# A sparse-expert encoder step: zero products before the first rows, the first eight experts from short lists, four v rows gathered ahead of the first dots

**Trace summary.** One profiled execution on the slowest core, in us unless ns is written; L12 is line 12 of the kernel. 1 busy time (PEld: TensorE's weight loads), 2 busy tenths in 40 slices (PEclk: granted clock), 3 DMA queues, 4 the chain that ended last, 5 costly groups with the idle time before them and its releaser, 6 DMA issues.

```text
span 1197.3 us, 11354 instructions
## 1 busy us (share of the span) xinstructions
PE 1049.2 (88%) x3313; PEld 512.7 (43%) x3313; DVE 794.1 (66%) x1941; ACT 362.9 (30%) x851; POOL 736.8 (62%) x774
## 2 busy tenths in 40 slices
PE   8999999998958988888969999997788788778886
PEld 4767565665424533433525355442223222223332
DVE  1738986999666677997546674784664664774344
ACT  2545235325232343332412224321213212222120
POOL 0003655567646677777746566776776777776774
PEclk9999999998989999999989999998999999999999
DMA  9956999899999999999999999999999999999997
GB/s 375 402 216 234 403 410 408 321 388 409 406 401 409 400 410 409 409 408 410 409 412 385 410 409 387 399 408 414 409 409 410 409 410 409 409 409 398 408 408 290
DMA packets 125629, 468.13 MB, mean 391 GB/s; under 512 B 14072, under 2 KB 17152, under 8 KB 123392
## 3 DMA queue, kind: packets, MB, share of 16 engines
q0 software_dynamic: 110592, 402.70, 85.2%
q1 hardware_dynamic: 14976, 64.70, 13.6%
HBM read 462.86 MB, written 4.42 MB: 390 GB/s over the span
## 4 chain that ended last, share of the span: by engine, by line
DMA 28%; PE 22%; DVE 15%; POOL 12%; issue 6%; ACT 1%; POOLq 0%; DVEq 0%; ACTq 0%
DMA UV<-in_p_v,EIDX 18%; PE PSUM L1964 16%; DMA UV<-in_p_u,EIDX 10%; POOL UV L579 6%; DVE UV L1461 6%; POOL UV L564 6%; PE PSUM L1743 2%; PE PSUM L1717 1%; DVE SEL L213 1%; DVE SEL L219 1%; DVE UV L215 1%; PE PSUM L1686 1%; DVE SEL L211 1%; PE PSUM L1760 1%; DVE SEL L217 1%
## 5 line engine op out<-in xcount | busy, mean ns | idle before, releaser
L1964 PE MATMUL PSUM<-UV,DIAG 128*128 128x512 f32 x1500 | 728.2, 618 | 125.7 <-DMA UV<-in_p_v,EIDX 120.9
L1461 DVE CUSTOM_DVE_ANT_0 UV<-UV,PSUM 128x1024 f32<-128x1024 f32 x384 | 464.7, 1218 | 298.7 <-DMA UV<-in_p_u,EIDX 294.5
L564 POOL DMA_INDIRECT UV<-in_p_u,EIDX x384 | 366.6, 955 | 237.7 <-DVE EIDX L1275 98.3
L1964 PEld LDWEIGHTS PSUM<-UV,DIAG 128*128 128x128 f32 x1500 | 266.4, 192 | 525.4 <-DMA UV<-in_p_v,EIDX 298.2
L579 POOL DMA_INDIRECT UV<-in_p_v,EIDX x376 | 361.1, 960 | 206.5 <-PE PSUM L1964 129.6
L996 ACT ACTIVATE DIAG<-CST,WGT 128x128 f32<-128x128 f32 x375 | 149.2, 401 | 691.0 <-PE PSUM L1964 690.3
L1544 PE MATMUL PSUM<-WR,XW 128*128 128x512 f32 (+1 forms) x128 | 50.6, 554 | 0.1
L1553 PE MATMUL PSUM<-XW,WR 128*128 128x256 f32 x192 | 42.3, 379 | 0.0
L1553 PEld LDWEIGHTS PSUM<-XW,WR 128*128 128x128 f32 x192 | 36.5, 190 | 6.8 <-issue 1.9
L1544 PEld LDWEIGHTS PSUM<-WR,XW 128*128 128x128 f32 x128 | 24.2, 190 | 25.3 <-issue 22.7
L1461 DVE DVE_READ_ACCUMULATOR2_ANT DOTS<- 128x1 f32 x384 | 31.6, 82 | 0.0
(11 more groups left out here) (286 smaller groups left out, 828.3 us busy)
## 6 DMA issues: line engine op xcount, KB each, us to landing
WR<-in_w_o SPq DMA_DIRECT2D x13, 512.0 KB, 8.1
UV<-in_p_u,EIDX POOLq DMA_INDIRECT x384, 11.1
UV<-in_p_v,EIDX POOLq DMA_INDIRECT x384, 11.0
WR<-in_p_wq SPq DMA_DIRECT2D x10, 512.0 KB, 7.3
UV<-in_w_o SPq DMA_DIRECT2D x2, 2048.0 KB, 11.8
UV<-in_p_wq SPq DMA_DIRECT2D x2, 2048.0 KB, 8.8
WR<-in_w_B SPq DMA_DIRECT2D x2, 2048.0 KB, 8.0
UV<-in_w_B SPq DMA_DIRECT2D x4, 512.0 KB, 6.6
```

The costliest lines, as they stand in the source:

```text
L564: nc.gpsimd.indirect_dma_start(UBUF[n % RU], None, a["p_u"], bass.IndirectOffsetOnAxis(EIDX[:, n:n + 1], 0)).then_inc(u_got[n % RU], 16)
L1461: v.tensor_tensor_reduce(out=row, in0=row, in1=XNP, scale=1.0, scalar=0.0, op0=ALU.mult, op1=ALU.add, accum_out=DOTS[:, i % 2, s:s + 1]).t ...
L1964: ins = mm(bank[6 + k][:, :], DIAG[:, m % ND, :], VBUF[m % RV][:, k * 512:(k + 1) * 512], start=False, stop=m % SLOTS == SLOTS - 1 or m == ...
```

**Old kernel.**

| what | value |
|---|---|
| median of 3 runs | 1198.31 us (1198.03 to 1199.46) |
| profiled execution | 1199.08 us, span 1197.3 us |
| TensorE busy, VectorE busy, GpSimd busy | 1049.2, 794.1, 736.8 us |
| HBM traffic over the span | 390 GB/s; 402.70 MB by the gathers |
| one table load of ScalarE | 1283 ns |
| DMA busy share, 92 to 96 us / 112 to 116 / 116 to 120 / 120 to 124 | 0.01 / 0.58 / 0.79 / 0.95 |
| DMA busy share, 130 to 210 us (windows of 5 or 10 us) | 0.99 to 1.06 |
| DMA busy share, 220 to 230 us | 0.70 |
| TensorE busy, 130 to 240 us | 110.00 of 110.00 us |
| issue to landing of the four quarters of the first weights (B0), median | 6.6 us |
| issue to landing of the two halves of the second (B1), median | 11.3 us |

**Task.**

```python
xn = rmsnorm(x, norm1); z = xn @ w_in                 # 1024 x 3400
a_o, state = hgrn2_scan(...)                          # 4 heads, gated recurrence
b_o = dsa_attend(...)                                 # 8 heads, top-64 / top-68 keys
h = x + concat(rmsnorm_head(a_o) * silu(a_g), b_o) @ w_o
# experts: PEER, 8 heads, 128 x 128 product keys, 16 experts per head and token
q = (rmsnorm(h) @ p_wq).reshape(n, 8, 2, 64)
s = einsum('nhcd,hckd->nhck', q, subkeys)             # 2 lists of 128 scores
sv, si = top_k(s, 16)
cand = sv[:, :, 0, :, None] + sv[:, :, 1, None, :]    # 16 x 16 sums
fv, fi = top_k(cand, 16); eidx = row * 128 + column
g = softmax(fv)
act = gelu(einsum('nd,nhkd->nhk', xn2, u[eidx]))      # u, v: 16384 x 1024
y = h + einsum('nhk,nhkd->nd', g * act, v[eidx])
```

**Change tried.** Three things are edited. At the start of TensorE's program, eight products of zeros no longer wait for the identity, and the later group of such products has two in place of four. In the choice of head 0 of tile 0, the first eight experts come from the first eight entries of both lists (64 sums) before the lists are completed to sixteen; the other eight are taken from all 256 sums as before. The v buffers are numbered from another place in UV, each early gather waits for the one query head whose weights its buffer holds, and v rows 0 to 3 are gathered right behind u rows 0 to 7. On ScalarE the silu of the gate moves behind the root for the head norm, and a small root is added ahead of the copy of the attention output.

```diff
--- before.py
+++ after.py
@@ -35,7 +35,7 @@
 PH, PK, NKEY = 8, 16, 128
 HEADS = NT * PH
 SLOTS = PH * PK
-RU, RV, ND = 8, 6, 6
+RU, RV, ND, EARLY = 8, 6, 6, 4
 
 LAGS = ((0, 28), (50, 50), (200, 45), (300, 30), (320, 30), (371, 13), (384, 13))
 
@@ -201,8 +201,8 @@
     return CHOICES[t] + (2 if h == 0 else 3 + 2 * h)
 
 
-def top16(own, v, rows, slot, pace):
-    for step in range(5):
+def top16(own, v, rows, slot, pace, steps=range(5)):
+    for step in steps:
         yield slot + step // pace
         for row, values, at in rows:
             own.caught_up(len(rows) - 1)
@@ -303,7 +303,8 @@
 
         UV = sb("UV", 4 * WCOLS)
         UBUF = [UV[:, s * D:(s + 1) * D] for s in range(RU)]
-        VBUF = [UV[:, (RU + s) * D:(RU + s + 1) * D] for s in range(RV)]
+
+        VBUF = [UV[:, (RU + (s + 4) % RV) * D:(RU + (s + 4) % RV + 1) * D] for s in range(RV)]
         SS, CAND = view(UV, (RU + RV) * D, PH, 2, NKEY), view(UV, (RU + RV) * D, PH, PK, PK)
 
         WR = sb("WR", 3 * WCOLS)
@@ -582,15 +583,22 @@
 
 
             take(pool, ("wo", 0, 1))
-            asked = 0
-            for n in range(HEADS * PK):
+            for n in range(RU):
+                if n >= 4:
+                    take(pool, ("qq", 0, n - 4))
+                gather_u(n)
+
+            for n in range(EARLY):
+                if n >= 2:
+                    take(pool, ("qq", 0, n + 2))
+                gather_v(n)
+            asked = RU
+            for n in range(EARLY, HEADS * PK):
                 while asked < min(HEADS * PK, slot_at(max(0, n - RV)) + min(n, RV) + 1):
-                    if asked == 4:
-                        take(pool, ("qq", 0, 3))
                     gather_u(asked)
                     asked += 1
-                if n == 0:
-                    take(pool, ("qq", 0, 7))
+                if n < RV:
+                    take(pool, ("qq", 0, n + 2))
                 gather_v(n)
 
         @block.scalar
@@ -949,9 +957,10 @@
             out_pt(0, 0, 0)
             out_pt(0, 1, 0)
             square_o(0)
-            copy_out(("gp", 0), SG[0], heads4, func=ACT.Silu)
+            own.done(nc.scalar.activation(SMALLC[:, 73:74], STD1[:, 0:1], ACT.Sqrt))
             copy_out(("pv", 0), MIXB, heads4)
             std_o(0)
+            copy_out(("gp", 0), SG[0], heads4, func=ACT.Silu)
 
             for t in (1, 2):
                 squares(t, X[t], XW[:, D:2 * D])
@@ -1237,17 +1246,26 @@
                 yield slot
                 stored(dve, ("se", t, h, 0))
                 stored(dve, ("se", t, h, 1))
-                yield from top16(own, v, [(SS[:, h, c, :], SV[:, c, :], SIU[:, c, :].bitcast(U32)) for c in range(2)], slot, 5)
+                lists = [(SS[:, h, c, :], SV[:, c, :], SIU[:, c, :].bitcast(U32)) for c in range(2)]
+                if (t, h) == (0, 0):
+
+                    yield from top16(own, v, lists, slot, 5, range(2))
+                    own.caught_up()
+                    own.mark(v.tensor_copy(SIF[:, :, 0:8], SIU[:, :, 0:8].bitcast(U32)))
+                    few = SCORE[:, 0:64]
+                    own.done(v.tensor_tensor(few.rearrange("p (i j) -> p i j", i=8), wide(SV[:, 0, 0:8], 2, 8), wide(SV[:, 1, 0:8], 1, 8), ALU.add))
+                    own.done(v.max(FV[:, 0:8], few))
+                    own.done(v.max_index(FI[:, 0:8].bitcast(U32), FV[:, 0:8], few))
+                    yield from decode(t, h, 0, 8, slot + 1, 3)
+                    yield from top16(own, v, lists, slot, 5, range(2, 5))
+                else:
+                    yield from top16(own, v, lists, slot, 5)
                 yield slot + 1
                 own.caught_up()
                 own.mark(v.tensor_copy(SIF, SIU.bitcast(U32)))
                 own.done(v.tensor_tensor(CAND[:, h], wide(SV[:, 0], 2, PK), wide(SV[:, 1], 1, PK), ALU.add))
                 row = CAND[:, h].rearrange("p i j -> p (i j)")
                 if (t, h) == (0, 0):
-
-                    own.done(v.max(FV[:, 0:8], row))
-                    own.done(v.max_index(FI[:, 0:8].bitcast(U32), FV[:, 0:8], row))
-                    yield from decode(t, h, 0, 8, slot + 1)
                     own.done(v.match_replace(out=row, in_to_replace=FV[:, 0:8], in_values=row, imm_value=PICKED))
                     own.done(v.max(FV[:, 8:16], row))
                     own.done(v.max_index(FI[:, 8:16].bitcast(U32), FV[:, 8:16], row))
@@ -1257,20 +1275,20 @@
                 own.caught_up()
                 yield from decode(t, h, 8 if (t, h) == (0, 0) else 0, PK, slot + 2)
 
-            def decode(t, h, lo, hi, slot):
-
-                k, n = slice(lo, hi), hi - lo
-                own.mark(v.tensor_scalar(FPART[:, 0, k].bitcast(U32), FI[:, k].bitcast(U32), 4, None, ALU.logical_shift_right))
-                own.mark(v.tensor_scalar(FPART[:, 1, k].bitcast(U32), FI[:, k].bitcast(U32), PK - 1, None, ALU.bitwise_and))
+            def decode(t, h, lo, hi, slot, bits=4):
+
+                k, n, j = slice(lo, hi), hi - lo, slice(0, 1 << bits)
+                own.mark(v.tensor_scalar(FPART[:, 0, k].bitcast(U32), FI[:, k].bitcast(U32), bits, None, ALU.logical_shift_right))
+                own.mark(v.tensor_scalar(FPART[:, 1, k].bitcast(U32), FI[:, k].bitcast(U32), (1 << bits) - 1, None, ALU.bitwise_and))
                 own.caught_up()
 
                 own.done(v.tensor_copy(FPF[:, :, k], FPART[:, :, k].bitcast(U32)), top_ready if hi == PK else None)
-                iota = wide(wide(IOTA, 1, n), 1, 2)
-                own.done(v.tensor_tensor(OH[:, :, k], wide(FPF[:, :, k], 3, PK), iota, ALU.is_equal))
+                iota = wide(wide(IOTA[:, j], 1, n), 1, 2)
+                own.done(v.tensor_tensor(OH[:, :, k, j], wide(FPF[:, :, k], 3, 1 << bits), iota, ALU.is_equal))
                 if n == PK:
                     yield slot + 1
-                own.done(v.tensor_tensor(OH[:, :, k], OH[:, :, k], wide(SIF, 2, n), ALU.mult))
-                own.done(v.tensor_reduce(EPART[:, :, k], OH[:, :, k], axis=AX, op=ALU.add))
+                own.done(v.tensor_tensor(OH[:, :, k, j], OH[:, :, k, j], wide(SIF[:, :, j], 2, n), ALU.mult))
+                own.done(v.tensor_reduce(EPART[:, :, k], OH[:, :, k, j], axis=AX, op=ALU.add))
                 at = slice((t * PH + h) * PK + lo, (t * PH + h) * PK + hi)
                 own.done(v.scalar_tensor_tensor(out=EIDX[:, at], in0=EPART[:, 0, k], scalar=float(NKEY),
                                                 in1=EPART[:, 1, k], op0=ALU.mult, op1=ALU.add), heads_chosen)
@@ -1883,14 +1901,14 @@
                     yield 240 + 2 * b
                     outer(b)
 
-            pe.wait_ge(id_in, 16)
 
             pe.wait_ge(att_zero, 1)
             idle(8)
+            pe.wait_ge(id_in, 16)
             pe.wait_ge(x_in[0], 16)
             for g in range(2):
                 transposes(("xt", 0, g), [X[0][:, (4 * g + c) * P:(4 * g + c + 1) * P] for c in range(4)])
-            idle(4)
+            idle(2)
             stored(pe, ("xt", 0, 0))
             rows_of(("bp", 0, 0), XNT2, weights("B0"))
             pe.wait_ge(lb_in, 16)
```

**Forecast.** TensorE, not the gathers, was taken to set the pace where the change acts. Savings of 0.5 (start) + 0.4 (output product) + 0 (gathers) = 0.9 us took 1198.3 to 1197.4 us; predicted 1197.3 us, range 1194.3 to 1199.3 us.

**Outcome.** Change in run time: +0.24%.

The changed kernel took 1201.86 us in the median (1199.80 to 1203.92, 16 executions), the kernel before 1199.06 us (1197.96 to 1200.00, 16 executions): ratio 1.0024, 95% interval 1.0017 to 1.0032. It is slower by about 2.8 us. Two further executions of the changed kernel are on record: the profiled one took 1201.74 us with a span of 1199.9 us, the other 1205.07 us.

What follows compares the result with a forecast made beforehand.

Steps and rivals of the forecast that it cites:

- the one at the output product: TensorE's 0.92 us wait for the attention copy behind the silu: moving the silu back saves about 0.4 us.
- The way to slower that was named: Wait for lower-bound rows exceeds 2 us, TensorE's clock halves: 3.4 us more, 1200.8 us; chance of over 0.2% slower 0.10.
- The start: First weights' product near 7.2 us in place of 10.06; lower-bound rows hold the next, so about 0.5 us stays.
- Counting nothing for the gathers: Gathers start about 2.7 us earlier, early v rows fill a 5 us hole; both end at TensorE's v sum: 0 us.

**Why the prediction was wrong.**

The forecast was 1197.3 us with a range of 1194.3 to 1199.3 us, from a sum of 0.9 us of savings (by which it would be 1197.4 us). The kernel took 1201.86 us against 1199.06 us and is slower.

**The main cause: the silu of the gate was moved behind the copy of the attention output, but the silu is what frees the bank into which the output product writes the second half of its columns.** TensorE's program waits for both banks before it starts on the first half. So the product starts at 73.93 us, when the silu has ended, and not when its input is there (71.30 us). That is 1.98 us later than it would with the old order. About 1.3 us of the wait is a second table load of ScalarE, which stands ahead of the silu in the new order. After this wait of 2.91 us TensorE's granted clock falls to 0.50, which stretches the product from 7.11 to 8.80 us, 1.69 us more. Less 0.91 us gained at the start, this is the 2.76 us by which TensorE's first sum of v rows is late in the profiled execution. With ScalarE's order put back alone, the kernel took 1198.33 us (the kernel before, timed beside these runs, 1198.83 us); with the new order alone in the kernel before, 1201.53 us; and with the silu left late but each half of the product's columns waiting for its own bank only, 1197.60 us.

**The step that failed** is the one at the output product. The prediction read that TensorE waited 0.92 us there for the attention copy, which ScalarE made behind the silu, and counted: "with the silu moved back about 0.4 us goes". In place of 0.4 us saved, the runs show 1.98 us more of waiting and 1.69 us of slower matmuls. The step took the named releaser of the old wait, the attention copy, for the only condition, and moved the silu without asking who waits for it. The kernel's order of products held the answer: the gate projection is the last user of that bank before the output product. In the profile of before both conditions were met 0.6 us apart (the silu ended at 71.98 us, the copy at 72.61 us), and the row of the wait names the last one alone. The 0.4 us was really there to be had: the copy did end 0.40 us earlier (72.61 - 0.91 - 71.30), and with a wait by halves the product started at 71.16 us, against 71.79 us in the old order with all other edits the same (0.08 us of the 0.63 us comes from the start).

**The clock, right as a danger, was put at the wrong wait.** The way to slower that was named was a fall of the clock at the start, in the wait for the lower-bound rows, at a price of 3.4 us. That wait was 1.62 us and the second product took 7.13 us as before; with the zeros alone moved it was 2.12 us, again with 7.13 us. The 1200.8 us that this way gives lies near the measured 1201.86 us by luck, as it comes from another wait. The fall came almost 60 us later, behind a wait of 2.91 us that no step had foreseen. With eleven products of zeros put into that wait, the output product still started at 73.93 us, its matmuls took the usual time, the first v sum came 1.67 us earlier, and the kernel took 1199.69 us. The granted clock of 0.50 is 1.2 GHz, of the two levels the lower. The Trainium skill says in "TensorE: Matmul & The Clock Gate", section "What's actually happening", that the throttled state is the default and activity releases it. The trace agrees: the clock was 0.50 from about 75.2 us, behind the idle stretch, and 1.00 again by 79 us, when the product had run for some 5 us. It was not down at once, though: it still read 1.00 for the first 1.3 us of the product.

**The start was right in mechanism, and its size was larger than estimated.** Of 2.7 us by which the first product moved (10.06 to 7.38 us) 0.91 us stayed, where 0.5 us was estimated, because the lower-bound rows, which the second product waits for, were there at about 16.1 us and not after 16.3 us. In the timings this 0.9 us is not resolved: with the zeros alone moved the ratio was 1.0002 (0.9992 to 1.0011), and the median of the spans was no shorter (1197.5 against 1197.4 us). With only ScalarE's order put back it was 0.8 us shorter (1196.2 against 1197.0 us).

**Counting nothing for the gathers was right.** The prediction said that a gather which starts earlier only lengthens GpSimd's wait for TensorE's first v sum. Short lists, new buffer numbers and four early v rows alone gave 1199.04 us against 1199.29 us, ratio 0.9997 (0.9988 to 1.0006). The first gather came 2.35 us earlier (2.7 us was forecast) and this and the early v rows went into GpSimd's wait for the first v sum, 6.78 us before and 11.94 us with these edits; the sum itself came at 165.31 us, before at 165.21 us.

**Why nothing was given back later:** from the first v sum to the end of the span it is 1032.1 us before (1197.3 - 165.21), 1031.9 us after, and between 1031.4 and 1032.1 us in the six other kernels, whose first v sums spread from 163.52 to 170.95 us. So what moved that sum moved the end of the profiled execution by as much, to within 0.7 us.

**What to carry to other kernels.**

Before an instruction is moved back, list all that waits for it, the buffer or bank that it frees as well as the value that it makes: the releaser named beside a wait is only the last of several conditions, and here the next one was met only 0.6 us before it. When an activation is moved, look at the table loads between it and its new neighbours too: here one of 1.28 us came to lie in the wait. Where TensorE is the pace setter, a wait can have a second price, the clock after it; in the profiled execution 1.98 us more of waiting cost 1.69 us of slow matmuls. Find the first instruction that everything later is locked to (here the first v sum), and count a saving only if it moves that one.

**What was not expected of the hardware.**

- A wait of 2.91 us on TensorE was enough to bring the clock down, and in the changed kernel's profiled execution the fall came after the wait: the granted clock was still 1.00 from 73.9 to 75.2 us, while the product already ran, and 0.50 after that. In the kernel before with ScalarE's new order it was down within the wait, at about 74.85 us, 2.2 us after the last matmul ended. The cost was 1.69 us in the one execution and about 3.0 us in the other. That fits the wide spread of both kernels' times (4.1 and 4.6 us between lowest and highest, 2.0 to 2.5 us for the kernel before, 2.0 us with the eleven products of zeros in the wait), but it is not shown, as one execution of each kernel was profiled, and with only ScalarE's order put back the spread was 3.7 us too. Behind waits of 1.62 us and 2.12 us at the start the next product took its usual 7.13 us.
- At the start the profile's granted clock reads 1.00 while the eight products of zeros take 0.45 us each; eleven of the same products took 0.23 us each at 70.90 us. So in this first stretch the column does not show the slower products, and the mean time of one product is the better reading.
- The added table switch cost the load and no more: ScalarE's load took 1.28 us and the silu started 1.29 us after the load had (71.94 and 73.23 us), the operation before having ended 0.01 us ahead of it. The Trainium skill gives in "ScalarE: Activation LUTs", section "What ACT_TABLE_LOAD costs", about 1283 ns for the load, which the trace matches, and about 1380 ns more for a drain at every switch, which this trace does not show; the measurement decides.
